# Second mixer of a two-block transformer kernel: scans' inputs behind the fifth tile, near products behind the sixth

## The edit

On TensorE `inputs()` stands straight behind tile 4, then tile 5, then `near_weights()`. ScalarE's near copies move from tile 4's turn of the loop to tile 5's. On VectorE the split of unit 8 and the skip terms change places. SyncE's program is the same.

```diff
             col_tile(4)
-            near_weights()
             pe.wait_ge(x_tok_copied, 4)
             inputs()
-            for n in range(5, 9):
+            col_tile(5)
+            near_weights()
+            for n in range(6, 9):
                 col_tile(n)
             outputs(0)
...
-                if n == 4:
+                if n == 5:
 
                     act.wait_ge(near_zero, 1)
                     act.wait_ge(near_ps, 1)
...
             scan(0)
+            lo(8)
             near_skip()
-            lo(8)
             scan(1)
```

## The computation

```python
def s5_mixer(u, ...):                      # u: first 512 columns of h @ w_in
    bu_re = einsum('bsgh,gph->bsgp', uf, bb_re)
    bu_im = einsum('bsgh,gph->bsgp', uf, bb_im)
    ... st_re, st_im = associative_scan(complex affine, (lam, bu))   # over the tokens
    y = einsum('bsgp,ghp->bsgh', st_re, c_re) - einsum('bsgp,ghp->bsgh', st_im, c_im) + d_skip * uf
    y = gelu(y); return y * sigmoid(y @ w_glu + b_glu)
```

## The kernel as it stood

| | us |
|---|---|
| median of 3 runs | 1287.07 (1286.27 to 1287.81) |
| the profiled execution | 1285.98 |
| its span | 1283.9 |
| TensorE matmul busy | 1262.2 (98%) |
| VectorE busy | 1014.8 (79%) |
| ScalarE busy | 604.8 (47%) |
| mean granted TensorE clock | 0.995 |

### Profiler output for the unedited kernel

How to read it: one execution, slowest core, us unless ns; L and a number is a source line. 1 busy time by engine, 2 the same in 40 slices (tenths; PEclk the granted TensorE clock), 3 DMA queues, 4 the chain that set the end, 5 groups by cost and what they waited for, 6 DMA issues and landing times.

```text
span 1283.9 us, 25426 instructions
## 1 busy us (share of the span) xinstructions
PE 1262.2 (98%) x10732; PEld 1218.7 (95%) x10732; DVE 1014.8 (79%) x1638; ACT 604.8 (47%) x864; POOL 88.8 (7%) x159
## 2 busy tenths in 40 slices
PE   9999999999999999999999999999999999999997
PEld 7999999989999999999999999999999987999997
DVE  4899998877988667999988877899976957766665
ACT  4544335576333636333335655333354466633333
POOL 0111110000111040111110000000001000000000
PEclk9999999999999999999999999999999999999999
DMA  9999997441888653999993424545543423554451
GB/s 369 378 400 388 363 364 282 152 144 65 317 328 319 236 199 117 360 372 349 355 382 131 159 89 154 225 164 197 212 135 117 165 75 107 193 194 172 182 196 50
DMA packets 66096, 293.83 MB, mean 229 GB/s; under 512 B 7744, under 2 KB 8896, under 8 KB 51904
## 3 DMA queue, kind: packets, MB, share of 16 engines
q1 hardware_dynamic: 47552, 225.10, 47.3%
q0 software_dynamic: 18432, 67.12, 13.1%
HBM read 291.14 MB, written 1.05 MB: 228 GB/s over the span
## 4 chain that ended last, share of the span: by engine, by line
PE 91%; DVE 4%; ACT 2%; issue 1%; DMA 1%; SPq 0%; DVEq 0%; ACTq 0%
PE gu_bank L608 16%; PE gu_bank L610 16%; PE gu_bank L609 16%; PE y_bank L608 8%; PE y_bank L609 7%; PE y_bank L610 7%; PE t_bank L608 2%; PE t_bank L610 2%; PE t_bank L609 2%; PE gu_bank L660 1%; PE gu_bank L661 1%; PE gu_bank L664 1%; PE gu_bank L595 1%; DVE dn_lo L1754 1%; PE y_bank L1040 1%
## 5 line engine op out<-in xcount | busy, mean ns | idle before, releaser
L608 PE MATMUL gu_bank<-hT_hi,gu_hi 128*128 128x256 f32 x1668 | 463.1, 278 | 3.2 <-DVE hT_lo L1740 1.5
L610 PE MATMUL gu_bank<-hT_hi,gu_lo 128*128 128x256 f32 x1668 | 462.6, 277 | 0.0
L609 PE MATMUL gu_bank<-hT_lo,gu_hi 128*128 128x256 f32 x1668 | 462.4, 277 | 0.0
L608 PEld LDWEIGHTS gu_bank<-hT_hi,gu_hi 128*128 128x128 f32 x1668 | 313.5, 188 | 5.2 <-issue 2.7
L609 PEld LDWEIGHTS gu_bank<-hT_lo,gu_hi 128*128 128x128 f32 x1668 | 313.9, 188 | 0.8
L610 PEld LDWEIGHTS gu_bank<-hT_hi,gu_lo 128*128 128x128 f32 x1668 | 313.8, 188 | 0.0
L1759 DVE TENSOR_TENSOR gu_lo<-raw_gu,gu_hi 128x2048 fp32r<-128x2048 f32 x105 | 240.7, 2293 | 35.7 <-ACT gu_hi L1293 30.3
L1293 ACT ACTIVATE gu_hi<-raw_gu 128x2048 fp32r<-128x2048 f32 x100 | 191.0, 1910 | 33.5 <-DMA raw_gu<-ffn_gu 33.5
L1310 ACT ACTIVATE sg<-gu_bank 128x256 f32<-128x256 f32 x88 | 33.7, 383 | 362.7 <-PE gu_bank L610 362.6
L1653 DVE SCALAR_TENSOR_TENSOR stage<-stage,c_row 128x1024 f32<-128x1024 f32 x128 | 150.6, 1220 | 0.0
L608 PE MATMUL y_bank<-act_hi,dn_hi 128*128 128x256 f32 x528 | 146.5, 278 | 2.0 <-DVE act_lo L1806 2.0
(11 more groups left out here) (480 smaller groups left out, 2262.7 us busy)
## 6 DMA issues: line engine op xcount, KB each, us to landing
raw_gu<-ffn_gu SPq DMA_DIRECT2D x110, 1024.0 KB, 6.7
stage<-ada POOLq DMA_DIRECT2D x128, 512.0 KB, 7.6
raw_dn<-ffn_dn SPq DMA_DIRECT2D x110, 512.0 KB, 3.7
ring<-mix_w SPq DMA_DIRECT2D x72, 512.0 KB, 3.9
stage<-ada SPq DMA_DIRECT2D x8, 512.0 KB, 14.5
pro<-ada SPq DMA_DIRECT2D x6, 512.0 KB, 13.8
x<-x_in SPq DMA_DIRECT2D x1, 1024.0 KB, 5.5
ring<-ada SPq DMA_DIRECT2D x2, 512.0 KB, 17.6
```

The lines of the kernel that those rows point to most:

```text
L608: pe.matmul(to, a[0], b[0], start=start, stop=False)
L609: pe.matmul(to, a[0], b[1], start=False, stop=False)
L610: return pe.matmul(to, a[1], b[0], start=False, stop=stop)
```

## Timing with the edit

New time over old: 1.0025, so close to no change.

The changed kernel takes 1289.73 us, median of 13 runs (1287.51 to 1291.12), the kernel before 1287.07 us in as many: 1.0025 times as long, 95% interval 1.0018 to 1.0033, so 2.3 to 4.2 us slower. Forecast were 1291.9 (1288.9 to 1294.6) and slower. The direction, the range and the main mechanism, the wait for the load, held. The delay was forecast as 4.8 us; it is 2.7 us between the medians and 3.4 us between the spans of the profiles.

What follows compares the result with a forecast made beforehand. TensorE, busy 98% of the span, was taken as the bound, with VectorE only 0.2 us from it. Unit 8's late load delays scan 1 by 4.9 us, taken as +4.8: 1287.07 + 4.8 = 1291.9 us, range 1288.9 to 1294.6.

Steps and rivals of the forecast that it cites:

- Inputs, no idle time, clock held: TensorE's scans' inputs: 256 passes in 7.46 us, ending at 987.74, without the 0.68 us idle time, clock at 1.00.
- Near products at 992.46: TensorE, behind the inputs and the sixth tile: near products end at 992.46, TensorE alone 4.1 us ahead.
- The load waits, landing at 999.84: SyncE's load of unit 8 waits for the near products, landing 7.38 us behind them and holding ScalarE's split.
- The lower bound, 3.4 us: Unit 8's shortest landing from issue, 4.4 us with 0.98 to issue; load sooner, 1288.9 us, chance 0.07.
- The estimate of 5.6 us from the first issue: Skill page's figure for three 0.52 MB loads up to unit 8; would make the sum +3.1 us.
- Behind the landing: ScalarE and VectorE behind unit 8's load: scan 1 starts 5.1 us behind the landing, at 1004.9.
- ScalarE's idle time, "some 9 us": ScalarE ahead of its split of unit 8: idle some 9 us, with the load named as releaser.
- TensorE's stall to 1001.4, about 6 us: TensorE between seventh and eighth tile: idle about 6 us until the sixth tile's copy, behind unit 8's split.
- VectorE alone sets the tenth tile, TensorE's outputs end at 1010.5: Start of the tenth tile: VectorE's split of unit 9 near 1012.0, later than TensorE's outputs; TensorE idle 1 to 2 us.
- The rival of the clock: TensorE's clock falls within the inputs or in the new stall: about +6.9 us, 1294.0 us; chance 0.14.
- The sum: Whole kernel: scan 1 4.9 us later, less slack of 0.2 us, taken as +4.8 us, 1291.9 us; chance 0.73.
- The faster rival: Unit 8 is there when ScalarE comes to its split: -3.7 us, 1283.4 us; chance 0.06.

Runs made afterwards that it cites:

- loads_late: The kernel before, with its w_glu loads (and units 8 to 10 behind them) waiting for the scans' inputs instead of the near products; 1285.81 us.
- pe_alone_units_first: Against the kernel before, only TensorE's order changed, and units 8, 9 and 10 loaded ahead of w_glu; 1284.88 us.
- units_first: The changed kernel with units 8, 9 and 10 loaded ahead of the two w_glu loads; 1282.67 us, run again 1283.25 us.
- filled_10: The changed kernel with 10 matmuls of no use on TensorE ahead of the eighth tile; 1290.25 us.
- pe_alone: The changed kernel with ScalarE's near copies and VectorE's skip terms back where they were, so only TensorE's order is changed; 1288.92 us.
- before_units_first: The kernel before, in its old order, with units 8, 9 and 10 loaded ahead of the w_glu loads; 1286.55 us.

## Afterwards

### Why the prediction came out as it did

- **Inputs, no idle time, clock held**: right. 256 passes in 7.31 us (7.46 forecast), end at 987.43 (987.74). loads_late shows, in the old order, that the idle time goes with the loads beside the inputs, and the low clock with the idle time. pe_alone_units_first had loads there and no idle time either, so their absence is enough but not needed.
- **Near products at 992.46**: 992.25.
- **The load waits, landing at 999.84**: the mechanism is right, units_first shows it; the size is what was off. I took the 6.4 us from issue to landing of the row before. It was 5.2 us, so unit 8 landed at 998.4: 1.2 of the 1.5 us by which the delay was forecast too large. The lower bound, 3.4 us, was further off. The estimate of 5.6 us from the first issue, +3.1 us in the sum, came nearer than the row: 6.05 us (992.38 to 998.43) and +3.3. The Trainium skill ("DMA: Bandwidth & Descriptors", section "Anatomy of one DMA") gives the fit behind it for transfers that GpSimd issues. These are SyncE's, so how near it came may be chance.
- **Behind the landing**: scan 1 4.8 us behind it instead of 5.1, since ScalarE started the near copies at once.
- **ScalarE's idle time, "some 9 us"**: 16.86 us. The forecast's own times, from the fifth tile's copy at 981.4 to a landing at 999.84, already gave some 18; the slip enters no sum.
- **TensorE's stall to 1001.4, about 6 us**: 4.52 us, to 999.86, the same 1.2 us and a little.
- **VectorE alone sets the tenth tile, TensorE's outputs end at 1010.5**: half right. They did end at 1010.5, but by luck: the stall ended 1.5 us sooner than forecast, and the low clock, which the forecast left out, gave about that back (without it, as in filled_10, 1.7 us sooner). VectorE's split was ready at 1010.33 and not near 1012.0, so TensorE, 0.2 us behind it, set the tenth tile as well, and the forecast wait of 1 to 2 us ahead of that tile, released by VectorE's split, is missing. The rival of the clock did happen in the stall, and its price was nearly hidden, as its counter-argument said; the distance in pe_alone shows it as soon as VectorE's chain is shorter.
- **The sum**: +4.8 forecast, +3.25 at scan 1, +3.26 at the tenth tile, +3.4 in the span; 1.0018 to 1.0033 of 1287 is +2.3 to +4.2 in the runs, and +2.7 between the medians.
- **The faster rival**: 1283.4 if unit 8 were there in time. units_first makes that condition true and gives 1282.67 and 1283.25.

### What to carry to other kernels

A piece of work that is moved carries the semaphore it raises with it: here near_ps also opened a load queue, and three weight loads stood behind that wait which had nothing to do with it. Before moving a step, list every queue that waits on its semaphore and everything behind those waits, and put what is needed first ahead of the wait; with that, the same reordering went from 3 us lost to some 3 or 4 us won here. Where two chains end together, removing one shows little, so test them in pairs.

### What the runs showed of the hardware

- A load's landing can vary by over 1 us, perhaps with one small transfer beside it. The same three transfers of 512 KB, issued in the same order, had unit 8 landed 6.4 us behind its issue in the kernel before and 5.2 us in the changed one, at nearly the same mean rate (362 and 348 GB/s). In the windows from issue to landing the kernel before moved 0.5 MB more, which must be of the units queued behind unit 8, and had one block of instructions in the middle:

```profile
q1 hardware_dynamic: 634, 2.34, 98.4%
q8 instruction: 1, 0.02, 0.9%
```

```profile
q1 hardware_dynamic: 498, 1.84, 97.3%
```

  In eight other kernels with these loads together and no such block in the first 5 us the landing took 5.1 to 5.8 us. That the block (about 1 us on one of 16 DMA engines, an estimate from its 1.0% share of 16 engines in 6 us) is the cause fits all ten profiles but wasn't tested by itself.
- Through 9.3 us of small passes in loads_late, 29 ns each, the granted clock stayed at 1.00. 0.68 us without instructions inside such a stretch was followed by 1.2 GHz in the kernel before, 1.94 us in before_units_first. The length of a wait alone doesn't tell: behind waits of 0.49 us (units_first again), 1.08 us (pe_alone_units_first) and 1.36 us (filled_10) the clock stayed at 1.00. Those three stood among or behind the matmuls of the tiles and the outputs, so what went before them differed too; behind 2.00 us ahead of the eighth tile in loads_late it was low.
- TensorE sat idle without a releaser ("issue") for 0.68, 1.94 and 0.49 us in three profiles with weights loaded beside the inputs, whose passes come every 29 ns, and never in that stretch in the profiles without. Two profiles with loads beside them (units_first, pe_alone_units_first) had none either. In these five the idle time shows only where the instruction block started over 6 us behind the fifth tile. That TensorE ran short of instructions is inferred from that order.
